# A decoder step on eight cores: v's LayerNorm moved ahead of the last taps, the gate's low parts moved, x loaded in three pieces

## What was changed

Six edits in one: x is loaded in pieces of 2, 2 and 4 tiles, with the first weight tile in two halves between them, all on the sync queue (before: two halves of x, on two queues). 20 warm-up products become 9. The auxiliary products of v, of the mixing and of c are put 4 to 6 tiles earlier, and v's LayerNorm on VectorE is interleaved with earlier taps. The mixing's bias is added in 3 instructions instead of 4. The first four chunks of B get their high parts behind tiles 50, 51, 53 and 54, and their low parts all behind c's centring and the sum of its squares; that square is now taken behind tile 52. Near the end, the low parts of G's first split chunk move from behind the last tile of F2 to behind the tile before it, and the high parts of G's second split chunk to behind that same tile.

```diff
-WARM_UP = 20
+WARM_UP = 9
-AUX_AT = {"v_mean": 37, "v_var": 42, "turn0": 47, "turn1": 47, "turn2": 48,
-          "mix0": 50, "mix1": 51, "mix2": 52, "mix3": 53, "c_mean": 55, "c_var": 59,
-          "norm2": FIRST["F1"] + 2, "norm3": FIRST["G"] + 2}
+AUX_AT = {"v_mean": 32, "v_var": 36, "turn0": 42, "turn1": 42, "turn2": 43,
+          "mix0": 44, "mix1": 45, "mix2": 47, "mix3": 48, "c_mean": 49, "c_var": 54,
+          "norm2": FIRST["F1"] + 3, "norm3": FIRST["G"] + 2}
-B_HIGH_AT, B_LOW_AT = (48, 50, 54, 55, 57, 58), (49, 51, 55, 55, 57, 58)
+B_HIGH_AT, B_LOW_AT = (50, 51, 53, 54, 57, 58), (55, 55, 55, 55, 57, 58)
...
-        if stage_of_chunk(_c) == "G" and not _middle:
-
-            _high, _low = FIRST["G"] - 1, [FIRST["G"], FIRST["G"]]
-        elif not _middle:
+        if stage_of_chunk(_c) == "G":
+
+            _low = [FIRST["G"], FIRST["G"]] if not _middle else [FIRST["G"] - 2] * 2
+        if stage_of_chunk(_c) == "F2" and not _middle:
             HIGH_BEFORE.setdefault(_high, []).append(_q)
...
-            load_x(sp, 0)
-            for piece in range(2 * PIECEWISE):
-                c, part = divmod(piece, 2)
-                made = w_loaded[c] if part else half_loaded[c]
-                sp.dma_start(weights[:, c, part * KD * P:(part + 1) * KD * P], io["first_tiles"][piece]).then_inc(made, 16)
+            load_x(0)
+            sp.dma_start(weights[:, 0, 0:half], io["half_tiles"][0]).then_inc(first_half_loaded, 16)
+            load_x(1)
+            sp.dma_start(weights[:, 0, half:tile_cols], io["half_tiles"][1]).then_inc(half_loaded[0], 16)
+            load_x(2)
+            sp.dma_start(weights[:, 0, tile_cols:], io["first_tiles"][0]).then_inc(w_loaded[0], 16)
+            sp.dma_start(weights[:, 1, 0:tile_cols], io["first_tiles"][1]).then_inc(half_loaded[1], 16)
+            sp.dma_start(weights[:, 1, tile_cols:], io["first_tiles"][2]).then_inc(w_loaded[1], 16)
...
             act.dma_start(cols[:, :], io["cols"]).then_inc(cols_loaded, 16)
-            load_x(act, 1)
...
+                if j == C_SQUARE_AT:
+                    act.wait_ge(c_centred, 1)
+                    act.activation(sq[:, :, 0:N], xa[:, :, :], ACT.Square).then_inc(c_squared, 1)
...
-            act.wait_ge(c_centred, 1)
-            act.activation(sq[:, :, 0:N], xa[:, :, :], ACT.Square).then_inc(c_squared, 1)
             high_parts(HIGH_AFTER[FIRST["B"] + 1])
...
-            convolve(3, 0, 5)
+            convolve(3, 0, 4)
             wait_aux(dve, "v_mean")
...
-            convolve(3, 5, 10)
+            convolve(3, 4, 8)
...
-            convolve(3, 10, 18)
+            convolve(3, 8, 15)
...
-            convolve(3, 18, TAPS)
+            convolve(3, 15, TAPS)
...
                 dve.tensor_tensor(gb[:, tiles, :], gb[:, tiles, :], u[:, tiles, :], ALU.mult).then_inc(gb_done, 1)
-                for _ in low_parts(AUX_AT[name] - 1):
-                    pass
...
             dve.tensor_tensor(xa[:, :, :], conv[:, :, :], over_tiles(mean[:, 0:N], KD), ALU.subtract).then_inc(c_centred, 1)
+            dve.wait_ge(c_squared, 1)
+            sum_tiles(sq, N, KD, sq)
             for _ in low_parts(FIRST["B"] - 1):
                 pass
-            dve.wait_ge(c_squared, 1)
-            sum_tiles(sq, N, KD, sq)
...
-                parts = low_parts(j)
-                if i == KD - 3:
-
-                    behind = parts
-                    next(parts), next(parts)
-                else:
-                    for _ in parts:
-                        pass
+                for _ in low_parts(j):
+                    pass
                 ple_rows_16(i)
-            for _ in behind:
-                pass
...
-V_SQUARE_AT, V_ROOT_AT, VN_AT, TURN_AT = 37, 41, 43, 46
-GB_HIGH_AT = 51
+V_SQUARE_AT, V_ROOT_AT, VN_AT, TURN_AT = 32, 35, 38, 41
+GB_HIGH_AT, C_SQUARE_AT = 48, 52
```

More of the change, by code:

```diff
@@ L196 @@
 SPLIT_PAIRS = [p for p in range(KF // 2) if is_split(WEIGHT0["F1"] // CHUNK_W + p)]
-X_PIECE, X_HALF = 2, 4
+X_PIECE = 2
+X_LOADS = ((0, 2), (2, 4), (4, 8))
 SCALED = 4
@@ L269, in build @@
         aux = ctx.enter_context(nc.psum_tensor("aux", [P, 2, 512], F32))
+        first_half_loaded = sem("first_half_loaded")
         half_loaded = [sem(f"half_loaded{c}") for c in range(PIECEWISE)]
         w_loaded = [sem(f"w_loaded{s}") for s in range(SLOTS)]
-        x_loaded = [sem(f"x_loaded{half}") for half in range(KD // X_HALF)]
+        x_loaded = [sem(f"x_loaded{n}") for n in range(len(X_LOADS))]
         cols_loaded, taps_loaded, hist_loaded, hist_placed = sem("cols_loaded"), sem("taps_loaded"), sem("hist_loaded"), sem("hist_placed")
@@ L347, in build @@
         aux_read |= {f"turn{g}": (v_turned, g + 1) for g in range(3)}
-        aux_read |= {f"mix{q}": (mixed, 1 + 4 * (q + 1)) for q in range(4)}
+        aux_read |= {f"mix{q}": (mixed, 1 + 3 * (q + 1)) for q in range(4)}
         AUX_NAMES = list(AUX)
@@ L363, in wait_aux, with load_x @@
             eng.wait_ge(aux_done, AUX[name] + 1)
-        def load_x(eng, half):
-            k = half * X_HALF
-            eng.dma_start(x[:, k:k + X_HALF, :], io["x"][half]).then_inc(x_loaded[half], 16)
         @block.sync
         def _(sp):
-            load_x(sp, 0)
-            for piece in range(2 * PIECEWISE):
-                c, part = divmod(piece, 2)
-                made = w_loaded[c] if part else half_loaded[c]
-                sp.dma_start(weights[:, c, part * KD * P:(part + 1) * KD * P], io["first_tiles"][piece]).then_inc(made, 16)
+            half, tile_cols = KD * P // 2, KD * P
+            def load_x(n):
+                k0, k1 = X_LOADS[n]
+                sp.dma_start(x[:, k0:k1, :], io[f"x{n}"]).then_inc(x_loaded[n], 16)
+            load_x(0)
[6 more added lines that the diff above has]
+            sp.dma_start(weights[:, 1, tile_cols:], io["first_tiles"][2]).then_inc(w_loaded[1], 16)
             for c in range(PIECEWISE, N_CHUNKS):
@@ L403, in weight @@
                 if c < PIECEWISE:
-                    if n == 0:
+                    if w == 0:
+                        pe.wait_ge(first_half_loaded, 16)
+                    if w in (KD // 2, CHUNK_W):
                         pe.wait_ge(half_loaded[c], 16)
@@ L630, in _ @@
             for k in range(KD):
-                if k % X_HALF == 0:
-                    act.wait_ge(x_loaded[k // X_HALF], 16)
+                if k in (0, 2, 4):
+                    act.wait_ge(x_loaded[k // 2], 16)
                 act.activation(xg[:, k, :], x[:, k, :], ACT.Copy, scale=col(G_MIX, k)).then_inc(xg_done, 1)
@@ L660, in _, with beside @@
             act.dma_start(io["window"], window_rows).then_inc(glu_stored, 16)
-            for i in range(KB):
-                evacuate("U", i, u[:, i, :], ACT.Gelu_apprx_tanh, col(B_U, i), u_done)
-                if FIRST["U"] + i == V_SQUARE_AT:
+            def beside(j):
+                if j == V_SQUARE_AT:
                     act.wait_ge(v_centred, 1)
                     act.activation(vsq[:, :, :], vt[:, :, :], ACT.Square).then_inc(v_squared, 1)
[L666 to L669, removed]
                 if j == V_ROOT_AT:
@@ L686, in _ @@
                     act.activation(gb_hl[:, 3 * q:3 * q + 3, 0, :], gb[:, 3 * q:3 * q + 3, :], ACT.Copy).then_inc(gb_hi_done, 1)
+                if j == C_SQUARE_AT:
+                    act.wait_ge(c_centred, 1)
+                    act.activation(sq[:, :, 0:N], xa[:, :, :], ACT.Square).then_inc(c_squared, 1)
+            for i in range(KB):
+                evacuate("U", i, u[:, i, :], ACT.Gelu_apprx_tanh, col(B_U, i), u_done)
+                beside(FIRST["U"] + i)
+            for i in range(2 * KD):
+                j = FIRST["GATES"] + i
+                dst = (gate_a, gate_b)[i % 2]
+                evacuate("GATES", i, dst[:, i // 2, :], ACT.Sigmoid, col((B_GA, B_GB)[i % 2], i // 2), gate_done)
+                beside(j)
                 high_parts(HIGH_AFTER.get(j, []))
-            act.wait_ge(c_centred, 1)
-            act.activation(sq[:, :, 0:N], xa[:, :, :], ACT.Square).then_inc(c_squared, 1)
             high_parts(HIGH_AFTER[FIRST["B"] + 1])
@@ L845, in _ @@
                 k = q * X_PIECE
-                dve.wait_ge(x_loaded[k // X_HALF], 16)
+                dve.wait_ge(x_loaded[min(q, 2)], 16)
                 dve.tensor_tensor(sq[:, k:k + X_PIECE, :], x[:, k:k + X_PIECE, :], x[:, k:k + X_PIECE, :], ALU.mult).then_inc(sq1_done, 1)
@@ L945, in _ @@
                 ps = aux_bank(name)
-                for c, p0, p1, off, g in ((0, 0, P, 0, 0), (1, 0, P // 2, CHUNK, 0), (1, P // 2, P, 2 * CHUNK, 1), (2, 0, P, 3 * CHUNK, 1)):
-                    dve.tensor_tensor(gb[p0:p1, 3 * q + c, 0:CHUNK], ps[p0:p1, off:off + CHUNK], bs_p[p0:p1, 2 * q + g, :], ALU.add).then_inc(mixed, 1)
-                dve.wait_ge(mixed, 1 + 4 * (q + 1))
+                parts = ps.rearrange("p (c t) -> p c t", t=CHUNK)
+                dve.tensor_tensor(gb[:, 3 * q:3 * q + 3:2, 0:CHUNK], parts[:, 0:4:3, :], bs_p[:, 2 * q:2 * q + 2, :], ALU.add).then_inc(mixed, 1)
```

(12 more changed lines are left out.)

## The program it belongs to

```
h = RMSNorm(x);  z = h @ W_in + b_in     # GLU halves | u, v | gates g_A, g_B
ya = silu(LayerNorm(depthwise_conv31(glu))) @ W_a_out
v  = LayerNorm(gelu(zv));  yb = (gelu(zu) * (tril(w_s) @ v + b_s)) @ W_b_out
m  = sigmoid(g_A) * ya + sigmoid(g_B) * yb;      x += m @ W_o
x += relu(RMSNorm(x) @ W1)^2 @ W2
x += sigmoid(RMSNorm(x) @ W_pg + b_pg) * (p @ W_pe);   y = RMSNorm(x)
```

## The kernel as it stood

| | |
|---|---|
| time, median of 3 runs | 299.12 us (298.88 to 299.29) |
| profiled execution: time / span of core 6, the slowest | 301.95 us / 300.2 us |
| spans of the 8 cores | 294.5 to 300.2 us |
| mean granted TensorE clock: cores 2, 4, 6 / the others | 0.989 to 0.990 / 0.996 to 0.998 |
| busy: PE, DVE, ACT, POOL | 95%, 84%, 55%, 18% |
| mean DMA rate | 290 GB/s |
| waits of PE on total (VectorE) / on gb (VectorE) | 2.7 us in 3 / 2.3 us in 1 |

### Profiler output for the unedited kernel

The page is one execution under the profiler, slowest core; times in us unless marked ns, Lnnn a source line. Parts: engine busy times, 40 slices in busy tenths (PEclk is TensorE's granted clock), DMA queues, the critical chain, the costliest instruction groups (busy, mean ns, idle before and its releaser), DMA issues.

```text
span 300.2 us, 6602 instructions; the slowest of 8 cores (294.5 to 300.2 us)
## 1 busy us (share of the span) xinstructions
PE 286.0 (95%) x2634; PEld 280.7 (93%) x2634; DVE 251.7 (84%) x572; ACT 164.7 (55%) x302; POOL 54.9 (18%) x91
## 2 busy tenths in 40 slices
PE   8899999999999996999999999999999999999792
PEld 8799999999999996989999999999999899999791
DVE  1559999999379945999779789999999999982984
ACT  3422113112237816298354796877768688871583
POOL 1021422000000000410046470342423100110100
PEclk9999999999999999799999999999999999999998
DMA  6999999999999999999998999999999999991001
GB/s 159 317 325 319 275 285 333 345 322 347 320 320 345 326 354 284 282 297 329 333 306 293 288 343 330 326 336 293 344 331 333 342 342 334 349 364 71 0 3 72
DMA packets 13711, 87.16 MB, mean 290 GB/s; under 512 B 1648, under 2 KB 2416, under 8 KB 3824
## 3 DMA queue, kind: packets, MB, share of 16 engines
q1 hardware_dynamic: 12240, 83.70, 85.3%
q10 hardware_dynamic: 1440, 3.04, 3.5%
HBM read 85.13 MB, written 1.60 MB: 289 GB/s over the span
## 4 chain that ended last, share of the span: by engine, by line
PE 49%; DVE 32%; DMA 10%; ACT 5%; issue 2%; POOL 1%; DVEq 0%; ACTq 0%
PE acc L431 28%; DVE w_lo L936 17%; PE acc L456 14%; DMA weights_ring<-weights_in 7%; PE acc L464 7%; DMA x<-x_in 3%; DVE halves L1043 2%; ACT w_hi L622 2%; DVE relu L1048 2%; DVE f L929 1%; DVE sq L823 1%; DVE gb L947 1%; DVE rstd L841 1%; DVE m L992 1%; DVE gb L929 1%
## 5 line engine op out<-in xcount | busy, mean ns | idle before, releaser
L936 DVE SCALAR_TENSOR_TENSOR w_lo<-weights_ring,w_hi 128x1024 f16<-128x1024 f32 x80 | 99.8, 1286 | 4.4 <-ACT w_hi L622 4.3
L431 PE MATMUL acc<-h,weights_ring 128*128 128x132 f32 (+1 forms) x832 | 101.2, 282 | 0.0
L431 PEld LDWEIGHTS acc<-h,weights_ring 128*128 128x128 f32 x832 | 100.4, 191 | 0.0
L622 ACT ACTIVATE w_hi<-weights_ring 128x1024 fp32r<-128x1024 f32 x80 | 79.6, 1046 | 11.3 <-DMA weights_ring<-weights_in 7.9
L884 DVE SCALAR_TENSOR_TENSOR acc<-glu,taps,acc 128x128 f32<-128x128 f32 x232 | 60.6, 347 | 0.0
L456 PE MATMUL acc<-f_hl,w_hi 128*128 128x264 f32 x256 | 35.4, 290 | 0.6 <-DVE f L929 0.6
L456 PE MATMUL acc<-xg_hl,w_hi 128*128 128x264 f32 x224 | 33.8, 293 | 0.0
L456 PEld LDWEIGHTS acc<-f_hl,w_hi 128*128 128x128 f32 x256 | 32.2, 189 | 0.8 <-POOL f_hl L792 0.8
L456 PEld LDWEIGHTS acc<-xg_hl,w_hi 128*128 128x128 f32 x224 | 28.8, 189 | 0.0
L792 POOL TENSOR_TENSOR f_hl<-f,f_hl 128x264 fp32r<-128x264 f32 x16 | 16.0, 999 | 37.9 <-ACT f L726 37.9
L431 PE MATMUL acc<-gate_b,weights_ring 128*128 128x132 f32 x160 | 19.1, 278 | 0.0
(11 more groups left out here) (130 smaller groups left out, 341.4 us busy)
## 6 DMA issues: line engine op xcount, KB each, us to landing
weights_ring<-weights_in SPq DMA_DIRECT2D x77, 1024.0 KB, 14.4
weights_ring<-first_tiles_in SPq DMA_DIRECT2D x4, 512.0 KB, 9.7
v_out<-vn ACTq DMA_DIRECT2D x1, 792.0 KB, 10.5
wm<-ws_t_in ACTq DMA_DIRECT2D x1, 512.0 KB, 10.1
bs_p<-bs_p_in ACTq DMA_DIRECT2D x1, 512.0 KB, 20.3
x<-x_in SPq DMA_DIRECT2D x1, 324.0 KB, 4.7
x<-x_in ACTq DMA_DIRECT2D x1, 324.0 KB, 8.5
y_out<-m SPq DMA_DIRECT2D x1, 264.0 KB, 2.1
```

The source lines that it names most:

```text
L431: last = pe.matmul(bank(j, n), w, operand(k), start=k == 0, stop=k == depth - 1)
L622: act.activation(high, raw, ACT.Copy, scale=UP).then_inc(w_hi_done, 1)
L936: dve.scalar_tensor_tensor(out=lower, in0=raw, scalar=UP, in1=high.bitcast(F32), op0=ALU.mult, op1=ALU.subtract).then_inc(w_lo_done, 1)
```

## Expected

TensorE, busy 95% of the span, was taken to bound the kernel. Entering B 2.5 us earlier plus 1.9 us at the end, about 4.5 us, gave 294.6 us; the prediction was 294.4 us, range 290.8 to 297.6.

## On the chip

Change in run time: +1.0%.

The kernel became slower: 302.31 us (median of 4 runs, 301.08 to 303.10) against 299.16 us, a ratio of 1.0101 (95% interval 1.0079 to 1.0122). The profiled execution of the kernel before took 301.95 us, 2.8 us above its median, while that of the kernel after took 302.22 us, near its median. So the spans of the two profiles (300.2 and 300.5 us) understate the loss, and the spans of all 8 cores and their milestones say more. Executions in which the cores of one die ran at a lower clock throughout (two of the kernel before, 326.88 and 340.44 us) are left out of all times here.

What follows compares the result with a forecast made beforehand.

Steps and rivals of the forecast that it cites:

- a new wait of 3 to 4 us: Middle, ahead of tile 54: TensorE waits 3 to 4 us for c's total, taking back most of start and middle gains.
- the unlikely case: Middle: the wait at c's variance grows to 7 us, lowering every core's clock, 300.5 us; chance of slower 0.04.
- the chunks' landings: Middle: landings at 114.61 and 117.73 us come no earlier; ScalarE makes both chunks' high parts until about 119.7.
- the sum of v's variance: Ahead of B, at v's variance: a wait of about 0.9 us was expected.
- The 2.5 us: Entry to B: TensorE gets there some 2.5 us earlier than before, the total for start and middle.
- the old wait in the mixing: Middle, 119.42 us: TensorE's 2.30 us wait, with lower clock behind it, goes as low parts leave the mixing loop.
- Start: Kernel start: x lands at 7.4 us instead of 9.76, so the first norm and all behind come about 2.3 us earlier.
- End: Between F2 and norm3: 2.63 us of low parts move one tile earlier; the 1.93 us wait goes nearly whole.

## Review

### Why the prediction was wrong

It forecast 294.4 us and faster; 302.3 us and slower by 1.0% was measured.

**The main cause** of the slowdown is the place at which ScalarE squares c, the convolution's output less its mean. The square stood behind tile 52, and so behind the high parts of B's first two chunks (4 us of ScalarE), while the product that needs the sum of the squares had been moved forward to tile 54. TensorE then waits 2.7 us on every core, and on 4 of 8 cores in the profiled execution the granted clock falls to the 1.2 GHz level behind that wait: two tiles that take 3.8 us at full clock took up to 6.5 us. The slowest core sets the time, so the worst of these counts. With the square alone moved two tiles forward, ahead of those high parts, the kernel took 296.5 us instead of 302.3, faster than before (ratio 0.991). The Trainium skill, "PSUM — Partial Sum Buffer", section "Engine vs sequencer instructions", says that the queues of ScalarE, VectorE and GpSimdE are strict first in, first out; the trace agrees: c was centred at 114.66 us and squared at 122.42, with both chunks in between.

**The wait was foreseen, its cost was not: the first step that failed.** The prediction forecast a new wait of 3 to 4 us ahead of tile 54; 2.7 us came. It was priced as a wait alone, with the lower clock behind it kept for the unlikely case, although the kernel before already showed a stretch at lower clock behind a wait of 2.3 us. Its cause in the forecast was off as well: the chunks' landings were to hold ScalarE back, but no wait for a landing stands ahead of these high parts. ScalarE reached them only behind tile 50, at 117.7 us. In the forecast B, the stage behind tile 55, is entered 2.5 us earlier; it was entered 5.7 us later (mean of the cores), and the next stage, AO, 3.2 us later. Of the 5.7 us the wait is 2.7, the lower clock behind it 1.0 (4.8 us from that product to B, 3.7 with the square moved), the start 0.7, and two new waits of 0.4 each for the sum of v's variance (0.9 had been forecast) and for the copy of v (not forecast). The Trainium skill, "TensorE: Matmul & The Clock Gate", section "The HAM clock gate (the "warmup" mystery)", says that "the default state is throttled, and activity releases the throttle"; the trace agrees in kind, with 0.50 granted on core 0 at 125 to 130 us behind the wait, and 1.00 on all 8 cores once the wait was gone.

**The 2.5 us were not the sum of their terms.** The forecast named 2.3 us gained at the start and 2.3 by the old wait in the mixing, against 3 to 4 us for the new wait and 0.9 at v's variance. That gives -0.3 to 0.7 us. Only the lower clock behind the old wait could bring it near 2.5: on its core it was 6.25 us from the end of that wait to c's first product, 4.47 over the same way on a core without the wait, so 1.8 us more.

**And the old wait was one core's.** It stood on one core of an execution that took 2.8 us longer than the median. The other seven cores had instead 0.9 to 2.6 us ahead of the last part of B's first tile, for the low parts of gb, B's other operand. That wait did go: from B's first product to AO's it is 17.9 us instead of 20.3. What took it back, even with the square moved, lies ahead of B, which is entered 2.2 us later than with the end of the change alone: 0.6 us of start, 0.4 us each for the sum of v's variance and the copy of v, and 0.2 us for c's second product, which now stands ahead of B; the remaining 0.6 us the rows give to no single wait. With the square moved, AO begins at 143.03 us; with the end of the change alone on the kernel before, at 143.01. So with the square moved, all that the change does ahead of AO is worth nothing measurable.

**Start: the step that failed outright.** x in three pieces was to bring the norm 2.3 us earlier, by an estimate of 7.4 us for the last landing, when 1.2 MB had moved. The last piece landed at 9.0 us in the mean of the cores (before: 9.3), and the first product that needs the norm came 0.7 us later, not earlier. On core 0 it landed at 8.88 us; by the page's first two slices (157 and 314 GB/s in 7.5 us each) about 1.6 MB had moved by then, an estimate, so some 0.4 MB that the forecast didn't count came in ahead of it. Which transfers these were, the runs don't show. With nine warm-ups TensorE then has little to do before x is there (2.50 us of work in 5 to 10 us on core 0), and 7 of 8 cores stood at a lower clock at 10 to 15 us, where before none did. With 20 warm-ups put back, 2 did, and that product came 0.66 us earlier, about when it had come before the change, but the kernel still took 303.1 us. So the start failed to give its 2.3 us, and isn't what made the kernel slower.

**End: right.** The low parts of G's first split chunk fitted into VectorE's idle time one tile earlier, and the way from G's first product to the sum for norm3 fell from 5.7 to 3.7 us, as forecast (1.9). Alone on the kernel before, this part gave 296.0 us (ratio 0.989). With the square moved the whole change gave 296.5 us, so the end is all of its gain that these runs can tell.

Not tried: c's second product put back to tile 59 with the square left late, and x's three pieces put back alone. So the runs show that the square and the product were too close together, and that moving the square is enough, not which of them is the better one to move.

### What to carry to other kernels

When a product is moved forward, move its whole chain of producers, and look at what stands ahead of each link in its engine's program order: here 4 us of unrelated ScalarE work, and two tiles, stood ahead of a square of 1.1 us. Add up a forecast's terms before its total is used. Price a wait of TensorE with the stretch at half clock that may follow it, and on 8 cores with the unluckiest core. Read the waits of all cores before one is credited: the slowest core of one execution may show a wait that no other core has.

### What the runs showed of the hardware

Behind the same wait of 2.7 us the granted clock falls on some cores and not on others: on 4 of 8 in the kernel after, on 7 of 8 with 20 warm-ups. Where it falls, the time from that wait to B is up to 3.1 us longer (6.85 against 3.74 us). The kernel before shows the same with its waits of 2.4 and 2.6 us: on core 2 the clock stayed, on core 4 it fell. TensorE's timeline and the stretch of 120 to 135 us, core 2 first:

```profile
126.88 0.51 PE L456 MATMUL acc<-gb_hl,w_hi 128*128 128x264 f32 x2 [2.60 <-POOL gb_hl L792]
...
120.00:135.00 15.00, 12.34 (x122) 11.70 (x121) 14.77 (x22) 10.32 (x14) 3.08 (x3) 1.00 1.00 322
```

```profile
126.68 0.51 PE L456 MATMUL acc<-gb_hl,w_hi 128*128 128x264 f32 x2 [2.40 <-POOL gb_hl L792]
...
120.00:135.00 15.00, 12.60 (x110) 12.14 (x109) 14.77 (x22) 9.20 (x12) 4.12 (x3) 0.89 0.99 323
```

A core that loses its clock at the start need not lose it later, and one that keeps it may: in the kernel after, cores 1, 2, 4 and 5 lost some at 10 to 15 us and kept it at 120 to 135, core 7 the other way round, and with 20 warm-ups five more cores did as core 7.

Splitting x into three pieces on one queue, each with its own weights between, brought the first piece, a quarter of x, early (3.6 us against 4.9 for the first half, means of the cores), and the last hardly earlier (9.0 against 9.3). It is the last one that the norm needs.
